# Reversed order on half of the cores, one state fewer per group, packed step-size weights and a new program order on every engine

### Which function is being tuned?

```python
u = rms_norm(x, norm_mix)
q, k, v, z, xbc, dt_raw, gate_raw = split(u @ w_in)
y_attn = windowed_gqa(q, k, v, attn_sink) @ w_br_attn     # |t - s| <= 128
# branch B: Mamba-2, 4 groups x 8 heads, state 128, chunks of 128 tokens
xbc = silu(depthwise_conv5(xbc) + conv_b)                 # xs | bm | cm
dt = softplus(dt_raw.reshape(b, L, 2, 32) + dt_bias)      # forward, backward
a = -exp(a_log)
y_fwd = ssd_chunked(xs, dt[:, :, 0], a[0], bm, cm)
y_bwd = flip(ssd_chunked(flip(xs), flip(dt[:, :, 1]), a[1], flip(bm), flip(cm)))
#   per chunk: y = (cm bm^T * decay) @ xdt  +  (cm @ state entering the chunk) * exp(acum)
y = rms_norm((y_fwd + y_bwd + d_skip * xs) * silu(z), ssm_norm) @ w_br_ssm
x = x + (sigmoid(gA) * y_attn + sigmoid(gB) * y) @ w_out
x = x + cross_attention(x, mem)
x = x + swiglu_ffn(x)
return rms_norm(x, norm_final)
```

### What was edited?

Cores 2 and 3 of each sequence (by position) take the sequence reversed, with the taps reversed and the two directions of the scan swapped, and their result is reversed on the host. With that FAR_SLOT lies on the same side as RIGHT on every core, so its state is added to RIGHT's in PSUM, and each group has two states, state copies and offsets in place of three. The weights of the step sizes have their high and low parts side by side, 128 columns, so that one product with the high part of the tokens does the work of two; the halves are added by a product with a paired identity when the step sizes are turned. The banks and waits of the stage follow. The call order on SyncE, TensorE, ScalarE, VectorE and GpSimd is new throughout.

```diff
+CON_PAIR = CON_BWD + 3 * SSMH
+NCON = CON_PAIR + 2 * SSMH
...
-    m.w_dt_lo = r.take(KT, 2 * SSMH, split=True)
-    m.w_dt_hi = r.take(KT, 2 * SSMH, split=True)
+    m.w_dt_parts = r.take(KT, 4 * SSMH, split=True)
...
     def states(p, a):
...
-        pe.matmul(ps[:, 5 + a], m.b_tm[:, OTHERS[a]], m.xs[:, OTHERS[a]], start=True, stop=True).then_inc(sem["st_done"], 1)
+        if p and a == 0:
+            pe.wait_ge(sem["y_read"], p)
+        elif p and a == 1:
+            pe.wait_ge(sem["off_read"], 2 * p)
         elif a == 1:
             pe.wait_ge(sem["q_rest"], 2)
+        mm = pe.matmul(ps[:, 6 if a else 5], m.b_tm[:, OTHERS[a]], m.xs[:, OTHERS[a]], start=a < 2, stop=a != 1)
+        if a != 1:
+            mm.then_inc(sem["st_done"], 1)
...
     def offsets(p, a):
-        pe.wait_ge(sem["st_ready"], 3 * p + (2 if a == 0 else 3))
-        if a == 2:
-            pe.wait_ge(sem["cb_ready"], 2 * p + 2)
-        pe.matmul(ps[:, (6, 7, 5)[a]], m.conv_c, m.states[:, a], start=True, stop=True).then_inc(sem["off_done"], 1)
+        pe.wait_ge(sem["st_ready"], 2 * p + a + 1)
+        if a == 0 and p:
+            pe.wait_ge(sem["turn_lo"], TURN["y", p - 1] + 1)
+        pe.matmul(ps[:, 7 - a], m.conv_c, m.states[:, a], start=True, stop=True).then_inc(sem["off_done"], 1)
...
     def step_sizes():
         for kt in range(KT):
-            mm = product(pe, ps[0:2 * SSMH, 2], (m.w_dt_hi[:, kt], m.w_dt_lo[:, kt]), (m.u_hi[:, kt], m.u_lo[:, kt]),
-                         kt == 0, kt == KT - 1)
+            if kt == 0:
+                pe.matmul(ps[:, 2], m.w_dt_parts[:, kt], m.u_hi[:, kt], start=True, stop=False)
+            mm = pe.matmul(ps[0:2 * SSMH, 2], m.w_dt_parts[:, kt, 0:2 * SSMH], m.u_lo[:, kt], start=False, stop=False)
+            if kt:
+                mm = pe.matmul(ps[:, 2], m.w_dt_parts[:, kt], m.u_hi[:, kt], start=False, stop=kt == KT - 1)
...
     def turn_step_sizes():
+        pe.wait_ge(sem["con_landed"], 16)
         for i, s in enumerate((OWN,) + OTHERS):
-            mm = pe.transpose(ps[:, 3, i * 2 * SSMH:(i + 1) * 2 * SSMH], m.dt_rows[0:2 * SSMH, s * P:(s + 1) * P],
-                              ident[0:2 * SSMH, 0:2 * SSMH])
+            mm = pe.matmul(ps[:, 3, i * 2 * SSMH:(i + 1) * 2 * SSMH], m.dt_rows[:, s * P:(s + 1) * P],
+                           m.con[:, CON_PAIR:CON_PAIR + 2 * SSMH], start=True, stop=True)
...
     def read_offset(p, a):
-        dve.tensor_tensor(heads(m.off[:, min(a, 1)]), heads(ps[:, (6, 7, 5)[a]]), e, ALU.mult).then_inc(sem["off_read"], 1)
+        dve.tensor_tensor(heads(m.off[:, a]), heads(ps[:, 7 - a]), e, ALU.mult).then_inc(sem["off_read"], 1)
...
     # one stretch of TensorE's order, group 1
     project(1, 0)
+    project(1, 1)
     states(0, 0)
     states(0, 1)
+    correlate(0)
     states(0, 2)
-    project(1, 1)
-    correlate(0)
-    project(1, 2)
     offsets(0, 0)
     offsets(0, 1)
-    offsets(0, 2)
+    project(1, 2)
     project(1, 3)
+    project(1, 4)
     conv_turn(1, 0)
-    project(1, 4)
+    project(1, 5)
     conv_turn(1, 1)
...
     # one stretch of the order of loads
+    unit("gu", 0, 1)
+    unit("down", 0)
     unit("wc", 3)
-    unit("gu", 0, 0)
-    unit("gu", 0, 1)
+    unit("gu", 3, 0)
+    unit("gu", 2, 0)
     unit("gu", 1, 0)
     unit("gu", 1, 1)
...
+def mirrored(core):
+    return core % SLOTS >= SLOTS // 2
```

More of the change, by code:

```diff
@@ L466, in sync_program @@
     tokens(0)
+    tokens(1)
     load_identity()
-    tokens(1)
     tokens(2)
     tokens(3)
+    first_half()
+    load_step_weights()
     load_token_gain()
-    first_half()
+    load_taps()
     unit("x", 0, 0)
+    unit("x", 0, 1)
     load_constants()
-    load_taps()
-    load_step_weights()
-    unit("x", 0, 1)
+    unit("q", 0, 0)
     load_rows()
-    unit("q", 0, 0)
     unit("q", 0, 1)
+    unit("q", 1, 1)
+    unit("q", 1, 0)
+    unit("bc", 0)
     load_reach()
-    unit("q", 1, 0)
-    unit("q", 1, 1)
-    unit("bc", 0)
     unit("z", 0, 0)
+    load_branch_gain()
     unit("z", 0, 1)
-    load_branch_gain()
     unit("x", 1, 0)
+    unit("bc", 1)
     unit("x", 1, 1)
-    unit("bc", 1)
     unit("z", 1, 0)
@@ L493, in sync_program @@
     load_sums(0)
+    unit("x", 2, 0)
     unit("z", 1, 1)
-    load_sums(1)
-    unit("x", 2, 0)
     unit("wb", 0, 0)
     unit("wb", 0, 1)
+    load_sums(1)
+    unit("bc", 2)
     unit("x", 2, 1)
-    unit("bc", 2)
     unit("z", 2, 0)
     unit("z", 2, 1)
-    load_sums(2)
     unit("x", 3, 0)
     unit("wb", 1, 0)
+    load_sums(2)
+    unit("x", 3, 1)
     unit("wb", 1, 1)
-    unit("x", 3, 1)
     unit("bc", 3)
+    unit("z", 3, 1)
     unit("z", 3, 0)
-    unit("z", 3, 1)
+    unit("wb", 2, 0)
+    unit("k")
+    unit("wb", 2, 1)
     load_sums(3)
-    unit("k")
-    unit("wb", 2, 0)
-    unit("wb", 2, 1)
     unit("v")
+    unit("gate", 0, 1)
     unit("gate", 0, 0)
-    unit("gate", 0, 1)
+    unit("gate", 1, 1)
     unit("gate", 1, 0)
-    unit("gate", 1, 1)
     unit("gate", 2, 0)
+    load_memory_gain()
     unit("gate", 2, 1)
-    load_memory_gain()
     unit("gate", 3, 0)
@@ L529, in sync_program @@
     unit("mk", 1)
-    load_resid()
+    unit("wa", 0)
     unit("mk", 2)
     unit("mk", 3)
-    unit("wa", 0)
+    unit("mv", 0)
     unit("wa", 1)
     unit("wa", 2)
+    load_gain("g_cross", 0)
+    load_resid()
     unit("wa", 3)
-    unit("mv", 0)
-    load_gain("g_cross", 0)
+    unit("wo", 1)
     unit("wo", 0)
-    unit("wo", 1)
     unit("wo", 2)
@@ L544, in sync_program @@
     unit("wq", 0)
+    unit("wq", 2)
     unit("wq", 1)
-    unit("wq", 2)
     unit("wq", 3)
     unit("mv", 2)
+    unit("wc", 0)
+    load_gain("g_ffn", 2)
     unit("mv", 3)
-    unit("wc", 0)
+    unit("wc", 2)
+    unit("gu", 0, 0)
     unit("wc", 1)
-    load_gain("g_ffn", 2)
-    unit("wc", 2)
+    unit("gu", 0, 1)
+    unit("down", 0)
     unit("wc", 3)
-    unit("gu", 0, 0)
-    unit("gu", 0, 1)
+    unit("gu", 3, 0)
+    unit("gu", 2, 0)
     unit("gu", 1, 0)
     unit("gu", 1, 1)
-    unit("gu", 2, 0)
+    unit("gu", 3, 1)
+    unit("gu", 4, 0)
     unit("gu", 2, 1)
-    unit("down", 0)
-    unit("gu", 3, 0)
-    unit("gu", 3, 1)
+    unit("gu", 4, 1)
     unit("down", 1)
-    unit("gu", 4, 0)
-    unit("gu", 4, 1)
     unit("down", 2)
+    unit("gu", 6, 0)
+    unit("down", 3)
+    unit("gu", 5, 1)
+    unit("down", 4)
     unit("gu", 5, 0)
[L569 to L572, removed]
+    unit("gu", 7, 1)
     unit("gu", 6, 1)
-    unit("down", 4)
+    unit("down", 5)
     unit("gu", 7, 0)
-    unit("gu", 7, 1)
-    unit("down", 5)
+    unit("gu", 9, 0)
     unit("gu", 8, 0)
@@ L979, in tensor_program @@
     project(0, 3)
-    conv_turn(0, 0)
     own_columns("q", 0, 0)
     own_columns("q", 0, 1)
-    conv_turn(0, 1)
+    conv_turn(0, 0)
     own_columns("q", 1, 0)
     own_columns("q", 1, 1)
+    turn_query(0)
+    conv_turn(0, 1)
     project(0, 4)
+    running_sums()
     conv_turn(0, 2)
-    turn_query(0)
-    turn_query(1)
     project(0, 5)
-    running_sums()
+    turn_sums()
     own_columns("z", 0, 0)
     conv_turn(0, 3)
-    turn_sums()
     own_columns("z", 0, 1)
+    turn_query(1)
     conv_turn(0, 4)
     project(1, 0)
+    project(1, 1)
     states(0, 0)
     states(0, 1)
+    correlate(0)
     states(0, 2)
-    project(1, 1)
-    correlate(0)
-    project(1, 2)
     offsets(0, 0)
     offsets(0, 1)
-    offsets(0, 2)
+    project(1, 2)
     project(1, 3)
+    project(1, 4)
     conv_turn(1, 0)
-    project(1, 4)
+    project(1, 5)
     conv_turn(1, 1)
-    project(1, 5)
+    own_columns("z", 1, 0)
+    conv_turn(1, 2)
+    own_columns("z", 1, 1)
     diagonal(0)
-    conv_turn(1, 2)
-    own_columns("z", 1, 0)
     conv_turn(1, 3)
-    own_columns("z", 1, 1)
+    project(2, 0)
+    turn_y(0)
     conv_turn(1, 4)
-    turn_y(0)
-    project(2, 0)
+    project(2, 1)
     states(1, 0)
+    branch(0, 0)
     states(1, 1)
+    correlate(1)
     states(1, 2)
-    project(2, 1)
-    correlate(1)
-    branch(0, 0)
     branch(0, 1)
-    project(2, 2)
     offsets(1, 0)
     offsets(1, 1)
-    offsets(1, 2)
+    project(2, 2)
     project(2, 3)
+    project(2, 4)
     conv_turn(2, 0)
-    project(2, 4)
+    project(2, 5)
     conv_turn(2, 1)
-    project(2, 5)
+    own_columns("z", 2, 0)
+    conv_turn(2, 2)
     diagonal(1)
-    conv_turn(2, 2)
-    own_columns("z", 2, 0)
     conv_turn(2, 3)
@@ L1043, in tensor_program @@
     project(3, 0)
+    project(3, 1)
+    branch(1, 0)
     states(2, 0)
     states(2, 1)
+    branch(1, 1)
     states(2, 2)
-    project(3, 1)
+    project(3, 2)
     correlate(2)
-    branch(1, 0)
-    branch(1, 1)
-    project(3, 2)
     offsets(2, 0)
     offsets(2, 1)
-    offsets(2, 2)
+    conv_turn(3, 0)
     project(3, 3)
-    conv_turn(3, 0)
     project(3, 4)
@@ L1302, in read_states @@
     def read_states(p, a):
-        act.wait_ge(sem["st_done"], 3 * p + a + 1)
-        if a == 0 and p:
-            act.wait_ge(sem["off_done"], 3 * p)
+        act.wait_ge(sem["st_done"], 2 * p + a + 1)
+        if p:
```

(264 more changed lines are left out.)

178 lines of the change are left out of this document (80 added, 98 removed).

### Where does the old version spend its time?

How to read it: one execution, slowest core, us unless ns; L and a number is a source line. 1 busy time by engine, 2 the same in 40 slices (tenths; PEclk the granted TensorE clock), 3 DMA queues, 4 the chain that set the end, 5 groups by cost and what they waited for, 6 DMA issues and landing times.

```text
span 551.7 us, 6829 instructions; the slowest of 8 cores (538.2 to 551.7 us)
## 1 busy us (share of the span) xinstructions
PE 511.5 (93%) x2637; PEld 420.5 (76%) x2637; DVE 423.6 (77%) x458; ACT 348.8 (63%) x410; POOL 82.2 (15%) x122
## 2 busy tenths in 40 slices
PE   3899999987999999989997999999999989999995
PEld 2677887775778777878876798978879868787784
DVE  2777997995879989967778976177775688887895
ACT  4766585447485655558468747555657687766773
POOL 0202123513253634351100000000000000000000
PEclk9899999997999999989998999999999999999998
DMA  8952976067125821785499954239992399999961
GB/s 216 339 171 86 287 239 155 0 184 273 65 89 130 328 84 70 151 308 177 129 287 312 348 225 165 77 119 279 332 334 119 126 325 319 327 313 345 374 271 39
DMA packets 18672, 117.43 MB, mean 213 GB/s; under 512 B 2192, under 2 KB 2640, under 8 KB 5968
## 3 DMA queue, kind: packets, MB, share of 16 engines
q1 hardware_dynamic: 18640, 117.00, 64.5%
HBM read 116.43 MB, written 0.56 MB: 212 GB/s over the span
## 4 chain that ended last, share of the span: by engine, by line
PE 59%; DMA 18%; DVE 11%; ACT 6%; issue 4%; SPq 1%; DVEq 0%; ACTq 0%
PE ps L359 18%; PE ps L363 17%; PE ps L362 17%; DMA ring<-w_all_dram 12%; DMA late<-w_all_dram 5%; DVE work L2033 3%; ACT w_hi L335 2%; DVE ring L341 2%; ACT work L1214 2%; PE ps L836 2%; PE ps L677 2%; DVE work L2074 1%; PE ps L821 1%; PE ps L689 1%; PE ps L607 1%
## 5 line engine op out<-in xcount | busy, mean ns | idle before, releaser
L341 DVE TENSOR_TENSOR ring<-ring,w_hi 128x2048 fp32r<-128x2048 f32 x71 | 163.6, 2309 | 30.8 <-ACT w_hi L335 29.9
L335 ACT ACTIVATE w_hi<-ring 128x2048 fp32r<-128x2048 f32 x71 | 136.2, 1921 | 55.6 <-DMA ring<-w_all_dram 28.1
L359 PE MATMUL ps<-tokens,w_hi 128*128 128x512 f32 (+2 forms) x272 | 101.4, 373 | 3.4 <-DVE tokens L1947 2.3
L362 PE MATMUL ps<-tokens,w_hi 128*128 128x512 f32 (+2 forms) x272 | 96.5, 355 | 0.0
L1214 ACT ACTIVATE work<-ps 128x512 f32<-128x512 f32 (+4 forms) x92 | 49.7, 556 | 67.5 <-PE ps L363 35.1
L363 PE MATMUL ps<-tokens,ring 128*128 128x512 f32 (+2 forms) x256 | 92.3, 361 | 0.0
L2033 DVE SCALAR_TENSOR_TENSOR work<-work,taps,work 128x512 f32<-128x512 f32 (+1 forms) x96 | 73.1, 765 | 5.6 <-POOL work L1822 2.9
L359 PE MATMUL ps<-w_hi,work 128*128 128x512 f32 x164 | 66.0, 402 | 3.8 <-DVE work L1932 2.8
L363 PE MATMUL ps<-w_hi,work 128*128 128x512 f32 x164 | 64.5, 393 | 0.0
L359 PEld LDWEIGHTS ps<-tokens,w_hi 128*128 128x128 f32 x272 | 52.0, 191 | 14.0 <-issue 3.9
L359 PE MATMUL ps<-w_hi,tokens 128*128 128x256 f32 (+1 forms) x168 | 59.0, 351 | 1.9 <-DVE ring L341 1.9
(11 more groups left out here) (200 smaller groups left out, 836.7 us busy)
## 6 DMA issues: line engine op xcount, KB each, us to landing
ring<-w_all_dram SPq DMA_DIRECT2D x71, 1024.0 KB, 10.0
late<-w_all_dram SPq DMA_DIRECT2D x15, 1024.0 KB, 11.0
tokens<-w_all_dram SPq DMA_DIRECT2D x12, 1024.0 KB, 24.8
work<-sums_dram SPq DMA_DIRECT2D x8, 512.0 KB, 7.1
work<-x_all_dram SPq DMA_DIRECT2D x4, 512.0 KB, 7.9
ring<-w_all_dram SPq DMA_DIRECT2D x2, 512.0 KB, 12.0
late<-g_ssm_dram SPq DMA_DIRECT2D x1, 1024.0 KB, 12.3
late<-mem_dram SPq DMA_DIRECT2D x1, 1024.0 KB, 7.2
```

What stands on the lines that cost most here:

```text
L335: act.activation(m.w_hi[:, u % NR_HI], m.raw[SLOT[u]], ACT.Copy).then_inc(sem["w_hi_ready"], 1)
L341: dve.tensor_tensor(m.w_lo[SLOT[u]], m.raw[SLOT[u]], m.w_hi[:, u % NR_HI].bitcast(F32), ALU.subtract).then_inc(sem["w_lo_dve"], 1)
L359: mm = pe.matmul(out, l_hi, r_hi, start=start, stop=False)
L362: pe.matmul(out, l_hi, r_lo, start=False, stop=False)
```

### How long did it take before?

| what | value |
|---|---|
| time, median of 3 runs | 550.55 us (550.39 to 562.44) |
| the profiled execution's own time | 553.44 us |
| its span, slowest core (core 3) | 551.7 us, mean granted clock 0.982 |
| fastest core (core 7) | 538.2 us, clock 0.990 |
| TensorE / VectorE / ScalarE / GpSimd busy | 511.5 / 423.6 / 348.8 / 82.2 us |
| DMA | 117.43 MB, mean 213 GB/s |
| TensorE and VectorE busy from 120 to 180 us | 54.36 and 48.28 us |
| TensorE busy, 300-360, 360-420, 420-480, 480-540 us | 57.60, 57.04, 57.28, 58.61 us |
| TensorE busy in the first 20 us | 8.05 us |

### Faster or slower?

Faster: a run takes 1.1% less time than it did.

| | before | changed |
|---|---|---|
| median | 550.55 us | 544.82 us |
| ratio, 95% interval | | 0.9894 (0.9855 to 0.9933) |
| profiled execution, slowest core | 551.7 us | 542.2 us (own time 544.12) |
| TensorE / VectorE / ScalarE / GpSimd busy | 511.5 / 423.6 / 348.8 / 82.2 us | 505.0 / 427.7 / 345.4 / 86.5 us |

The account below looks back on a forecast made before the run. TensorE was taken to bound the kernel; 550.55 us less 5.2 us of removed TensorE work and 3.5 us of waits taken back gave 541.9 us, range 533 to 552 us.

Parts of the forecast that it names:

- What bounds the kernel: Whole kernel: TensorE bounds it, busy 511.5 of 551.7 us on the slowest core; other engines' work counts only where TensorE waits.
- The work removed, 5.2 us: On TensorE: eight step-size products fewer give 1.8 us, one offset product fewer in each of four groups 3.4 us.
- a wash: Turns of the step sizes on TensorE: four small turns become four small products, claimed to cost no net time.
- waits taken back, "3 to 4 us": Grouped stage: shorter chain and new order recover about half of a 5.64 us convolved-tile wait and its slow clock.
- 7.2 us of work: On VectorE: each group loses one offset read and one addition, 1.8 us a group, 7.2 us in all.
- a small reserve: Loads: weights issued earlier past a blocked queue head, mentioned after the stretch beyond 300 us, where nothing is counted.
- The way to the other side: Engine interleaving opens two 5.64 us-kind waits with slow clock, plus a 7 us late weight: 566 us; over 2% slower, 0.08.

### Why was the prediction right in one term and wrong in the other?

The prediction made the kernel 8.65 us faster: 5.2 us for products taken from TensorE, and 3.5 us for waits of TensorE that a shorter VectorE chain and the new order would take back. The measured gain is 5.8 us (ratio 0.9894, interval 0.9855 to 0.9933, which is 3.7 to 8.0 us). The direction was right; of the two terms the first held and the second failed.

The experiments behind this compare neighbouring cores, one of which always finishes first (the leading core) and the other later (the lagging core), each with its like in the kernel before.

- **What bounds the kernel: right.** TensorE is busy for 93% of the span before and after, and its busy time fell from 511.5 to 505.0 us.
- **The work removed, 5.2 us: right, and rather low.** With both savings alone, in the old call order on every engine, the leading and lagging cores were 6.7 and 6.2 us faster. Two states a group alone gave 3.2 and 2.5 us (3.4 predicted). Packing alone gave 2.7 and 2.2 us (1.8 predicted, less 0.4 for the turns, which were called a wash and take 0.81 us in place of 0.39). **This removed TensorE work is the main cause of the measured gain.** The whole change stands at 7.7 and 7.0 us in the same measure, so the new order on five engines is worth about 1 us, which is hardly beyond the error. Why the savings bring some 1.5 us more than the 4.9 us of their products stays open.
- **The step that failed: waits taken back, "3 to 4 us".** The 5 us wait for a convolved tile did go. But the prediction laid it to a long chain through VectorE and ScalarE, and its cause was a weight stuck in the load queue behind a load that waits for VectorE: that weight landed 13.26 us after its issue, and ScalarE had it ahead of the tile. The queue's wait fell from 60.2 us to 6.2 us in the traces. New waits came in its place on the slow cores: 3.34 us for a weight's low part at 180 us, 1.9 to 2.6 us for another at about 476 us, 2.8 us at 112 us on one core. TensorE's idle time from 60 to 480 us is 17.4 to 20.5 us on the four slow cores before, 18.4 to 19.5 us on three of them after, and 18.0 to 19.0 us with the savings alone. So this term brought about 1 us in place of 3.5.
- **Why the new waits came: VectorE did not get lighter.** The prediction took 7.2 us of work from it. With the savings alone it is busy 417.4 to 420.6 us on the six cores whose granted clock is 0.99, in the mean 5.6 less than the 423.6 to 425.4 before; with the new orders it is 427. In the new order the same convolution pieces last 846 ns in place of 789, the two multiplications that gate and scale y 922 and 1053 ns in place of 692. The new order puts more of VectorE's work beside GpSimd's, 83 to 88 us of it in place of 64 to 70, and the extra length sits there alone: instructions that overlap GpSimd work are longer than the same ones without it by 23 to 24 us in all, against 14 to 16 before and 13 to 15 with the savings alone. The Trainium skill says in "SBUF — State Buffer", section "SBUF: two separate sides", that a VectorE operation with two SBUF inputs and a GpSimd operation that reads SBUF take turns at one port pair, held for the whole instruction; the trace agrees in direction, with 3.91 us for a low part beside GpSimd against 2.29 us without. That this slowing causes the 3.34 us wait is read from the chain of waits, where the three VectorE instructions ahead of it are 3.2 us longer than the same ones otherwise, and was not tried by a run of its own.
- **The order of loads as "a small reserve": wrong.** It belongs to the order on the engines. With the old loads under the new engine orders the leading and lagging cores are 5.5 and 13.2 us slower than before; with the new loads under the old engine orders 4.3 us of the savings are lost. Only the two together are worth their 1 us. The forecast treated the parts of the reordering as separable, and they are not.
- **The way to the other side, new waits of 5 us: not met in the kernel itself,** but met when the old order of loads was put back under the new engine orders: three waits, up to 10.7 us each.

### What carries over to other kernels?

Count the work that leaves the busiest engine, and trust that; count a wait as won only after looking for the engine that will end it next, here VectorE. An order of loads and an order of instructions are one schedule: change or judge them together. When two engines are laid side by side, look whether their instructions get longer, for busy time that should have fallen and rose is the sign.

### What did the runs show of the hardware?

- Neighbouring cores go unevenly. In every pair one core lags, by 7 to 9 us in the kernel before (538.9 and 546.1, 539.2 and 548.0) and 10 us in the changed one (531.5 and 541.0), and from run to run it is now the one, now the other. The kernel's time is that of a lagging core. The Trainium skill states in "Trainium Architecture — The Big Picture", section "The hierarchy (trn2)", that two such cores share one HBM stack; no run here shows that this is the cause.
- A VectorE instruction of fixed shape is not of fixed length: over eight cores the 128x512 convolution piece took 0.75 us with no GpSimd work beside it in either kernel, and with GpSimd busy for over half of its length 1.01 us in the mean before (16 of the 80 pieces of a core) and 1.15 us after (19 of them).
- A lower granted clock follows a wait of TensorE: behind the 3.34 us wait at 178.55 us on core 5 the products come every 0.43 us (179.32, 179.74, 180.17), the lower of its two levels, and from 181.93 us every 0.23 us again. The granted clock is 0.57 from 178 to 182 us and 1.00 from 182 to 186. So a wait costs more than its length.
